# Samples' queries spread over the partitions by f32 matmuls, and samples' rows issued ahead of the loads of C

## The diff under test

Two parts. First, SyncE issues the twelve row loads of the samples ahead of the first four loads of C, and not behind them. Second, the store of the queries to DRAM and the 16 broadcast loads of a layer are gone. In their place TensorE multiplies, for each sample and each half of 512 columns, a one-hot column of the f32 identity (broadcast to 128 columns) with the queries in SBUF, which puts the sample's row on all 128 partitions of PSUM bank 4; ScalarE copies it into `qb`. Each such matmul waits for the copy before it, since there is one bank, and each copy for the scores of the sample two earlier. ScalarE also waits for the fifth store of C before the stage.

```diff
@@ -421,10 +420,8 @@
         s_oa = sem("att_out_added")
 
         s_kv = [sem("kv_loaded%d" % i) for i in range(3)]
-        s_hqd = sem("sample_q_stored")
-        s_qb = [sem("sample_q_spread%d" % i) for i in range(2)]
-        APE = Steps(sem("sattn_pe"), ["hq0", "hq1", "sct", "pt"] + ["av%d" % s for s in range(R)] + ["atT", "co0", "co1"])
-        AACT = Steps(sem("sattn_act"), ["hq0", "hq1", "exp", "att", "atT"])
+        APE = Steps(sem("sattn_pe"), ["hq0", "hq1"] + [q for s in range(R) for q in ("q%d_0" % s, "q%d_1" % s)] + ["sct", "pt"] + ["av%d" % s for s in range(R)] + ["atT", "co0", "co1"])
+        AACT = Steps(sem("sattn_act"), ["hq0", "hq1"] + [q for s in range(R) for q in ("q%d_0" % s, "q%d_1" % s)] + ["exp", "att", "atT"])
         APOOL = Steps(sem("sattn_pool"), ["attz"])
         ADVE = Steps(sem("sattn_dve"), ["sc%d_%d" % (s, m) for s in range(R) for m in range(2)]
                      + ["max", "rec", "pn", "pT", "Pm", "co0", "co1"])
@@ -1654,15 +1651,15 @@
                 row(rb[32 * h:32 * h + 32, 0:4, :], I["ml_conv_w"][l][:, sl].partition_broadcast(32))
                 for j, n in ((4, "ml_skip"), (5, "ml_out_norm_g"), (6, "gm_v_norm_g"), (7, "ml_conv_b")):
                     row(rb[32 * h:32 * h + 32, j, :], I[n][l][sl].partition_broadcast(32))
-            e.wait_ge(s_rfull, ring_z(l, 1)[2])
-            for i in range(4):
-                c_load(e, l, i)
             e.wait_ge(s_szero, 3 * (l + 1))
             for h in range(4):
                 sl = slice(128 * h, 128 * h + 128)
                 row(cs[32 * h:32 * h + R, :, :], I["scv"][l][:, :, sl])
                 row(n0[32 * h:32 * h + R, :], I["sn"][l][:, sl])
                 row(m0[32 * h:32 * h + R, :], I["sm"][l][:, h:h + 1], allow_slow_non_contiguous=True)
+            e.wait_ge(s_rfull, ring_z(l, 1)[2])
+            for i in range(4):
+                c_load(e, l, i)
             c_load(e, l, 4)
             e.wait_ge(s_op, 4 * (G + 1))
             c_load(e, l, 5)
@@ -1839,6 +1836,14 @@
                         yield
 
         def pe_atts(e, l):
+            def spread(s, half):
+                if s + half == 0:
+                    e.wait_ge(AACT.sem, AACT.at(l, "hq1"))
+                else:
+                    e.wait_ge(AACT.sem, AACT.at(l, "q%d_%d" % ((s, 0) if half else (s - 1, 1))))
+                APE.inc(e.matmul(PS[:, 4, :], lhsT=identf[0:R, s:s + 1].to_broadcast([R, 128]),
+                                 rhs=hq_s[0:R, half * 512:(half + 1) * 512], start=True, stop=True), l, "q%d_%d" % (s, half))
+
             for hf in range(2):
                 if hf == 0:
                     e.wait_ge(s_hT, 2 * (l * N_PER + N_ATTS + 1))
@@ -1849,10 +1854,17 @@
                     ins = e.matmul(PS[0:R, 4, :], lhsT=hxTs[:, k, :], rhs=Wcq[:, k, hf * 512:(hf + 1) * 512],
                                    start=k == 0, stop=k == 7)
                 APE.inc(ins, l, "hq%d" % hf)
-                yield
-            for s in range(3 * R):
-                yield
-            e.wait_ge(AACT.sem, AACT.at(l, "hq1"))
+                if hf == 1:
+                    for half in range(2):
+                        spread(0, half)
+                yield
+            for s in range(1, R + 1):
+                for half in range(2):
+                    if s < R:
+                        spread(s, half)
+                    yield
+                yield
+            e.wait_ge(AACT.sem, AACT.at(l, "q%d_1" % (R - 1)))
             e.wait_ge(ADVE.sem, ADVE.at(l, "sc%d_1" % (R - 1)))
             for mt in range(2):
                 ins = e.transpose(PS[0:64, 4, mt * 128:(mt + 1) * 128], scT[:, mt, :, :].rearrange("p s h -> p (s h)"), identf[:])
@@ -1953,12 +1965,26 @@
                     yield
 
         def act_atts(e, l):
+            def spread(s, half):
+                e.wait_ge(APE.sem, APE.at(l, "q%d_%d" % (s, half)))
+                if s >= 2:
+                    e.wait_ge(ADVE.sem, ADVE.at(l, "sc%d_1" % (s - 2)))
+                AACT.inc(e.activation(out=qb[:, s % 2, half * 512:(half + 1) * 512], in_=PS[:, 4, :], func=AF.Copy),
+                         l, "q%d_%d" % (s, half))
+
             for hf in range(2):
                 e.wait_ge(APE.sem, APE.at(l, "hq%d" % hf))
                 AACT.inc(e.activation(out=hq_s[0:R, hf * 512:(hf + 1) * 512], in_=PS[0:R, 4, :], func=AF.Copy,
                                       scale=SC), l, "hq%d" % hf)
-                yield
-            for s in range(3 * R):
+                if hf == 1:
+                    for half in range(2):
+                        spread(0, half)
+                yield
+            for s in range(1, R + 1):
+                for half in range(2):
+                    if s < R:
+                        spread(s, half)
+                    yield
                 yield
             e.wait_ge(ADVE.sem, ADVE.at(l, "max"))
             AACT.inc(e.activation(out=p_sb[:, :], in_=PS[0:64, 4, 0:MEM], func=AF.Exp, bias=sst[:, 0:1],
@@ -2043,7 +2069,7 @@
             for s in range(R):
                 q = 2 * R * l + s
                 e.wait_ge(s_kv[q % 3], 16 * (q // 3 + 1))
-                e.wait_ge(s_qb[s % 2], 16 * (8 * l + s // 2 + 1))
+                e.wait_ge(AACT.sem, AACT.at(l, "q%d_1" % s))
                 for m in range(2):
                     for h in range(4):
                         kv = KV[:, q % 3, m, h * 256:(h + 1) * 256]
@@ -2107,16 +2133,11 @@
         def sp_att(e, l):
             for t in range(3):
                 kv_load(e, l, t)
-            e.wait_ge(AACT.sem, AACT.at(l, "hq1"))
-            e.dma_start(out=hqd[l], in_=hq_s[:, :]).then_inc(s_hqd, 16)
-            e.wait_ge(s_hqd, 16 * (l + 1))
             for t in range(2 * R):
                 if 2 <= t < R + 2:
                     e.wait_ge(ADVE.sem, ADVE.at(l, "sc%d_1" % (t - 2)))
                 elif t >= R + 2:
                     e.wait_ge(APE.sem, APE.at(l, "av%d" % (t - R - 2)))
-                if t < R:
-                    e.dma_start(out=qb[:, t % 2], in_=hqd[l, t].partition_broadcast(128)).then_inc(s_qb[t % 2], 16)
                 if 2 <= t < 2 * R - 1:
                     kv_load(e, l, t + 1)
             e.wait_ge(s_hn, l * N_PER + N_ATT + 16)
@@ -2398,6 +2419,7 @@
                         merge(act_mixB(e, l, g), 12, act_smp_first(e, l), NSE)
                 act_mix_end(e, l)
                 merge(act_smp(e, l), NSMP, act_memkv(e, l), NMK)
+                e.wait_ge(s_cso[4], 16 * (l + 1))
                 e.wait_ge(s_cso[5], 16 * (l + 1))
                 e.wait_ge(s_sst, 272 * (l + 1))
                 merge(act_att(e, l), NATT, act_atts(e, l), NATS)
```

More of the change, by code:

```diff
@@ L301, in build_nc @@
         assert pl[0] <= early_at
-        hqd = nc.dram_tensor("hqd", [DEPTH, R, D], F32, kind="Internal").ap()
         pl = [arena]
```

## What the kernel has to compute

```python
def _layer(x, mem_k, mem_v, conv_buf, C0, n0, m0, lw):
    h = _rmsnorm(x, g_mix)
    proj = h @ w_in
    ...
    x_ext = jnp.concatenate([conv_buf.astype(xm.dtype), xm], axis=1)
    conv_act = jax.nn.silu(_causal_conv(x_ext, ml_conv_w, ml_conv_b, S))
    ...
    hc, C, n, m = _mlstm(q, k, v, ig, lf, C0, n0, m0)
    ...
    x = x + jnp.concatenate([y_gm, y_ml], axis=-1) @ w_out
    hq = (_rmsnorm(x, g_xa) @ w_cq).reshape(B, S, XA_HEADS, XA_HEAD_DIM)
    sc = jnp.einsum('bshd,bmhd->bhsm', hq, mem_k) * (XA_HEAD_DIM ** -0.5)
    p = jax.nn.softmax(sc, axis=-1)
    att = jnp.einsum('bhsm,bmhd->bshd', p, mem_v).reshape(B, S, D_MODEL)
    x = x + att @ w_co
    hf = _rmsnorm(x, g_ffn)
    x = x + jnp.square(jax.nn.relu(hf @ w_up)) @ w_down
```

## Where the time went without the edit

| | |
|---|---|
| time before, median of 3 | 2290.18 us (2286.51 to 2291.96) |
| profiled execution | 2285.24 us |
| span of its slowest core | 2283.5 us (cores: 2258.6 to 2283.5) |
| granted TensorE clock, by core | 0.917 to 0.928 |
| TensorE matmul busy | 1918.1 us, 84% |
| VectorE busy | 1085.1 us, 48% |
| ScalarE busy | 899.9 us, 39% |
| GpSimd busy | 664.8 us, 29% |
| chain that ended last, by engine | PE 65%, DVE 12%, issue 7%, ACT 6%, DMA 5%, SPq 4% |
| in that chain | SPq L1646 2%, SPq L1642 2%, DMA qb<-hqd 2%, DVE KV L2050 2% |

### One profiled run, no edit

The page is one execution under the profiler, slowest core; times in us unless marked ns, Lnnn a source line. Parts: engine busy times, 40 slices in busy tenths (PEclk is TensorE's granted clock), DMA queues, the critical chain, the costliest instruction groups (busy, mean ns, idle before and its releaser), DMA issues.

```text
span 2283.5 us, 37987 instructions; the slowest of 8 cores (2258.6 to 2283.5 us)
## 1 busy us (share of the span) xinstructions
PE 1918.1 (84%) x12658; PEld 1051.3 (46%) x12658; DVE 1085.1 (48%) x2519; ACT 899.9 (39%) x1994; POOL 664.8 (29%) x864
## 2 busy tenths in 40 slices
PE   3789884657898999999968889836679899999998
PEld 2466553323345454545425656523234454545453
DVE  2555775637845222222226777744695523030307
ACT  2655753345545111111107666514464530303033
POOL 4343432010024333333324434401002251515052
PEclk9799997778999999999978989868899999999999
DMA  9476005378567131311044000157665630303103
GB/s 167 90 118 134 20 1 113 73 200 262 165 207 121 19 56 19 56 19 19 1 63 66 2 1 2 23 114 188 225 219 185 133 71 9 66 10 65 18 3 149
DMA packets 135864, 198.15 MB, mean 87 GB/s; under 512 B 11334, under 2 KB 94230, under 8 KB 135676
## 3 DMA queue, kind: packets, MB, share of 16 engines
q0 software_dynamic: 62688, 65.84, 19.3%
q1 hardware_dynamic: 72988, 129.90, 18.0%
HBM read 239.64 MB, written 22.04 MB: 115 GB/s over the span
## 4 chain that ended last, share of the span: by engine, by line
PE 65%; DVE 12%; issue 7%; ACT 6%; DMA 5%; SPq 4%; POOL 1%; DVEq 0%; ACTq 0%; POOLq 0%
PE PS L2189 20%; PE PS L2208 19%; PE PS L767 5%; PE PS L1773 4%; PE PS L1799 3%; DVE KV L2050 2%; PE PS L611 2%; DMA Win<-w_in 2%; SPq L1646 2%; DMA qb<-hqd 2%; SPq L1642 2%; PE PS L1873 1%; PE PS L577 1%; ACT hct L936 1%; DVE hn L483 1%
## 5 line engine op out<-in xcount | busy, mean ns | idle before, releaser
L2189 PE MATMUL PS<-hfT,Wup 128*128 128x420 bf16 (+1 forms) x2560 | 455.2, 339 | 1.9 <-ACT hfT L2232 1.9
L2208 PE MATMUL PS<-Wdn,aT 128*128 128x512 bf16 x2048 | 443.4, 379 | 0.0
L2251 ACT ACTIVATE rl<-PS 128x420 f32<-128x420 f32 (+1 forms) x320 | 164.9, 515 | 622.4 <-PE PS L2189 617.6
L2189 PEld LDWEIGHTS PS<-hfT,Wup 128*128 128x128 bf16 x2560 | 249.9, 98 | 196.6 <-issue 4.8
L2352 POOL TENSOR_TENSOR aT<-rl 128x420 bf16<-128x420 f32 (+1 forms) x320 | 281.1, 880 | 165.6 <-ACT rl L2251 165.2
L2208 PEld LDWEIGHTS PS<-Wdn,aT 128*128 128x128 bf16 x2048 | 199.7, 98 | 243.2 <-issue 3.5
L2301 DVE TENSOR_TENSOR xP<-PS,xP 128x512 f32<-128x512 f32 x256 | 174.3, 690 | 211.2 <-PE PS L2208 211.0
L2292 DVE TENSOR_TENSOR xS<-PS,xS 16x512 f32<-16x512 f32 x64 | 41.2, 679 | 434.0 <-PE PS L2200 433.2
L1265 POOL TENSOR_TENSOR small<-small,mhalf 128x4 f32<-128x4 f32 x32 | 67.3, 2102 | 282.8 <-DVE small L1102 282.8
L767 PE MATMUL PS<-Wout,hT 128*128 128x512 bf16 x512 | 142.9, 431 | 0.0
L1773 PE MATMUL PS<-Aw,hxT 128*128 128x512 bf16 x512 | 126.1, 399 | 0.2 <-DVE Pm L2068 0.2
(11 more groups left out here) (334 smaller groups left out, 2830.7 us busy)
## 6 DMA issues: line engine op xcount, KB each, us to landing
KV<-ck SPq DMA_DIRECT2D x32, 1024.0 KB, 8.8
KV<-cv SPq DMA_DIRECT2D x32, 1024.0 KB, 5.6
qb<-hqd SPq DMA_DIRECT2D x32, 512.0 KB, 5.9
Wup<-w_up POOLq DMA_DIRECT2D x16, 1024.0 KB, 10.3
Wdn<-w_down POOLq DMA_DIRECT2D x16, 1024.0 KB, 18.8
xP<-xp SPq DMA_DIRECT2D x8, 1024.0 KB, 9.3
Win<-w_in POOLq DMA_DIRECT2D x8, 1024.0 KB, 31.1
y_p<-yo SPq DMA_DIRECT2D x16, 512.0 KB, 2.7
```

The lines of the kernel that those rows point to most:

```text
L2189: ins = e.matmul(ps[:, 0:t1 - t0], lhsT=Wup[:, c % 3, kk, fc * 128:(fc + 1) * 128], rhs=hfT[:, kk, t0:t1], start=kk == 0, stop=kk == 7)
L2208: ins = e.matmul(ps, lhsT=aT[:, fc, j * 128:(j + 1) * 128], rhs=Wdn[:, (2 * fq + fc // 4) % 3, fc % 4, hf * 512:(hf + 1) * 512], start=fc ...
L2251: e.activation(out=rl[:, q % 2, 0:t1 - t0], in_=PS[:, i % 6, 0:t1 - t0], func=AF.Relu).then_inc(s_ff[i % 6], 1)
```

## Measured

Slower: a run takes 3.2% more time than it did.

The changed kernel took 2367.1 us (median of four) against 2291.07 us for the kernel before on the same chip; the ratio is 1.0318, with a 95% interval of 1.021 to 1.0427. It is slower, and lies far outside the range that was given. (Each of the two medians counts one slow execution, 2496.32 and 2497.55 us; such executions are left out of the ratio and of the times given for the experiments, and without them the medians here are 2354.16 and 2290.18 us.) The profiled execution took 2354.16 us, 68.9 us more than the one of before.

What follows compares the result with a forecast made beforehand. It took one DMA queue's order to end the wait in the mixer's tail, and TensorE to replace VectorE as the limit while samples are scored. The terms -31 + 10 = -21 us gave 2269 us, range 2252 to 2288.

Steps and rivals of the forecast that it cites:

- The rows first: Mixer's tail: sample rows issued before four loads of C land near 384 us, not 403; saves 18 and 13 us.
- the delayed loads of C: Mixer's tail: they slip some 6 us, are first read 27 us after the wait, and give nothing back.
- The cost of the spreads, "+10 us": Cross attention: the stretches where samples are scored grow some 5 us each after vanished waits are counted, +10 us.
- The price of one: Cross attention: one f32 spread of 512 columns takes 0.85 us, so 27 us for the 32 of a layer.
- The coupling: Cross attention: ScalarE, half idle while samples are scored, has room for the 64 copies; no cost given.
- TensorE as the new limit, its idle time filled: Scoring: 27 us more fill stretches of 112 and 96 us, busy 80.15 and 69.05; TensorE replaces VectorE as limit.
- What the change takes away: Cross attention: the broadcasts of the queries go, for which VectorE waited 24.7 us over both layers.
- The way to the other side: Spreads at low clock through one bank cost 20 us a layer, rows save 15; about 2315 us, chance 0.10 slower.

## Afterwards

### Why the prediction was wrong

It forecast 2269 us, 21 us faster: 31 us won by issuing the samples' rows before the loads of C, 10 us lost by spreading the queries with TensorE (a spread is one f32 matmul that puts half of a sample's query row on all 128 partitions). The kernel took 2367.1 us against 2291.07, and is 3.2% slower. The spreads, not the rows, made the loss. The main cause: matmuls over 16 of the 128 rows, in the number in which the change issues them and with a wait for a copy between them, held TensorE's granted clock low (0.78 in the mean of the stretch in which the samples are scored, and 0.50 for 27.3 us at a time with TensorE 94% busy), and every matmul in that stretch, the prompt's too, took up to twice as long (2.07 against 1.09 us for a spread, 1.03 against 0.60 us for two bf16 matmuls of the prompt). Padding the same matmuls to 128 rows with zeros brought the clock to 0.98, that stretch from 162.5 to 136.6 us in each layer, and the profiled execution of the kernel from 2354.16 to 2305.54 us.

Point by point:

- **The rows first: right, and nearly in size.** Forecast 18 and 13 us; the mixer's tail (from the zeroing of the rows to attention) became 15.4 and 11.6 us shorter, and VectorE's wait for the rows went from 22.41 to 4.43 us in layer 0. VectorE went on about 14 us behind the zeroing in layer 0, as the forecast had it (384 us, with the zeroing at 369.9). With that part alone the kernel took 2258.85 and 2261.22 us, against 2282.86 to 2294.97 us before. That the delayed loads of C would give nothing back held as well: in that run the stretch in which the samples are scored took 113.5 and 113.3 us, against 116.2 and 113.4 before.
- **The cost of the spreads, "+10 us": this is the step that failed.** It measured +95 us (46.3 and 49.1 us in the scoring stretches of the two layers, from the queries' projection to the transposes of the samples' scores). Three things were wrong in it.
- *The price of one.* I took 0.85 us at the high clock for each, below the 1.06 us of the row that I went by. It is 1.02 to 1.12 us there and 2.07 us at the low clock, and 1.40 us over all 64. The kernel before already had a mean clock of only 0.87 in this stretch of its first layer, so a price for the high clock alone was never safe. With the copies in place, 16 rows in place of 128 cost 26 us a layer.
- *The coupling.* I noted that ScalarE was half idle and so "has room for the copies". It had: it was busy 78.28 of 165.60 us. But room is not latency. Each spread waits for the copy before it, through one PSUM bank, and the copy stands in ScalarE's fixed order behind exponentials, for which ScalarE waited 38.6 us for VectorE's row maxima in layer 0 of the slowest core. With full rows and a clock of 0.98 the spreads cost 6 to 7 us a layer when nobody read them and 23 us when each waited for a copy: 16 to 17 us a layer for the coupling. With the queries in bf16 and one bf16 matmul for each spread, TensorE still waited 18.2 us in a layer for these copies. How much of the 17 is the single bank, how much the place of the copy in ScalarE's order, and how much the end of the loads through DRAM gave back, was not separated. Nor are the two terms independent: with 16 rows that nobody reads the stretch took 135.0 and 129.6 us, so that taken in this order the rows cost 16 and 9 us a layer and the coupling 28 and 33.
- *TensorE as the new limit, its idle time filled.* This sum added 27 us to busy times of 80 and 69 us in stretches of 112 and 96 us. With full rows (clock 0.97) and without coupling, 32 spreads cost 6 to 7 us a layer, near the 5 forecast; that run kept the loads through DRAM, so the nearness is in part luck. With the change itself the addition failed: TensorE's busy time in layer 0's stretch rose by 59 us, from 84.89 to 144.05, and with full rows to 108.10: 23 us are the spreads themselves, and 36 us the clock, which stretches the prompt's matmuls as well.
- **What the change takes away was worth little.** DMA traffic in the stretch fell from 230 to 106 GB/s and VectorE's idle time for the queries from 24.7 to 14.8 us over both layers. The loss of 95 us is almost four times the 24.7 us.
- **The way to the other side was named, and priced too low.** Low clock and ping-pong through one bank stood in the prediction at 20 us a layer with a chance of 0.10 for slower; both came, at 26 and 17 us a layer, with 6 to 7 more for the passes.

On the clock the trace says more than a busy share does. TensorE was busy 25.56 of 27.30 us at 1.2 GHz (94%), and with full rows 49.61 of 64.80 us at 2.4 GHz (77%). The Trainium skill, page "TensorE: Matmul & The Clock Gate", section "What's actually happening", says that the gate is set by how busy the engine has been recently. The busy time of the profile does not bear that out here: rows of zeros raised the clock from 0.78 to 0.98 while the busy share fell from 87% (144.05 of 165.60 us) to 79% (108.10 of 136.50 us).

On the passes, each bf16 spread done four times over cost nearly what one f32 spread did: a scoring stretch of 158.8 and 155.9 us against 162.5. The Trainium skill, page "FP8 and Floating Point Precision", section "TensorE Precision Notes", says that true FP32 makes four passes through the array; the runs here agree, but for the 4 to 7 us between the two.

### What to carry to other kernels

Before work is moved to TensorE because it has idle time, read the granted clock of that very stretch, and price the new matmuls and those already there at both clocks: contractions over a few partitions, 16 of 128 here, occupy the engine and can still let its clock fall. If such a matmul must be there, try padding it to all partitions with zeros: it costs no columns and won 26 us a layer here. And an engine with free time is not yet free in time: when two in-order programs hand one buffer back and forth, follow one hand-over through the timeline, and count what stands ahead of each half of it.

Try small loads that a compute engine waits for ahead of large ones in a queue: four large loads ahead of twelve small ones blocked the issue for 26.52 us in one layer; putting the small ones first won 27 us over two layers, and attention gave nothing back.

### What the hardware showed that I had not expected

- A granted clock of 0.50 with TensorE busy 94% of 27.3 us, where matmuls over 16 rows stand between matmuls over 128; 0.97 over the first 40 us with the same columns over 128 rows, 112 of them zeros. The type is not the cause: bf16 matmuls of 16 rows, four in place of one f32 matmul, gave 0.50 in the same place. Numbers of rows between 16 and 128, and added rows of anything but zeros, were not run.
- With 16-row spreads and no waits on copies, one core ran the same instructions at a clock of 0.96 in one layer (125.2 us) and 0.81 in the next (145.1 us). What decides between the two was not settled.
